# A two-layer trunk whose engines follow one list of steps: sample tile and its search first, the search in runs, key and value pages between projection tiles

### What does this kernel compute?

```python
def project(x, pos, norm_pre_l, w_in_l):
    h = rmsnorm(x, norm_pre_l)
    z = jnp.einsum('btd,de->bte', h, w_in_l)
    q, k, v, qi, ki, wi, ga, xb, gb, u, vc, gc = jnp.split(z, list(IN_OFFSETS), axis=-1)
...
def dsa_select(qi, wi, ki, pos_q, topk):
    s = jnp.einsum('bqhd,bld->bqhl', qi, ki).astype(jnp.float32) * IDX_DIM ** -0.5
    score = jnp.einsum('bqhl,bqh->bql', jax.nn.relu(s), wi.astype(jnp.float32))
    score = jnp.where(causal[None], score, NEG_INF)
    _, idx = lax.top_k(score, topk)
...
def attend_selected(q, ks, vs, valid):
    logits = jnp.einsum('bqhd,bqkhd->bqhk', q, ks).astype(jnp.float32) * HEAD_DIM ** -0.5
    logits = jnp.where(valid[:, :, None, :], logits, NEG_INF)
    p = jax.nn.softmax(logits, axis=-1).astype(vs.dtype)
    return jnp.einsum('bqhk,bqkhd->bqhd', p, vs)
...
    for l in range(DEPTH):
        ya = prompt_sparse_attention(q, k, v, qi, ki, wi)
        yb, pst = pool_mix(...)
        yc, _ = sgu_mix(...)
        xp = merge(xp, ya, yb, yc, ga, gb, gc, w_out[l], norm_post[l])
```

### What was edited?

One list, `ORDER`, now holds every step of a layer, and each engine walks that same list. The sample tile's qi, ki and q are projected first and its scores and search follow; the search is cut into runs (`("sel", first, end)`) with ropes, copies, the prompt scores and key steps between them, and so is the prompt search (`psel`) in two. Key and value steps are by pair of sequences (0 to 3, not by halves) and stand between projection tiles. The indexer keys come through the page ring, 16 DMAs for a group, and the ki weights have a place of their own in `zb`. Masks, exponentials and outputs go by pair. Prompt heads go two at a time, with four buffers of weights, and turn and value products come one pair later. The w_out products take one half of the columns for all tiles and then the other, and the next layer's first weights are requested ahead of the stores of x. The diff, cut to its core (the old lines of `_order` are left out):

```diff
 def _order():
+    s = []
+    def z(name, *tiles):
+        s.extend(("z", name, rt) for rt in tiles)
+    def rope(name, *tiles):
+        s.extend(("rope", name, rt) for rt in tiles)
+    def turned(name, *tiles):
+        s.extend(("T", name, rt) for rt in tiles)
+    def pi(i):
+        s.extend(("pi", i, h) for h in range(H))
+    z("qi", ST)
+    z("ki", ST)
+    rope("qi", ST)
+    rope("ki", ST)
+    z("qi", 0)
+    s.append(("norm", 4))
+    turned("qiT", ST)
+    turned("kiT", ST)
+    turned("whs", ST)
+    s.append(("x", 3))
+    z("q", ST)
+    rope("q", ST)
+    z("qi", 1)
+    s.append(("x", 4))
+    turned("qT", ST)
+    s.append(("queries",))
+    rope("qi", 0, 1)
+    for n in range(len(SI) + 1):
+        if n < len(SI):
+            s.append(("si", n))
+        if n > 0:
+            s.append(("hs", n - 1))
+            if n % PAIRS == 0:
+                s.append(("sc", n // PAIRS - 1))
+    s.append(("sel", 0, 3))
+    z("qi", 2, 3)
+    rope("qi", 2, 3)
+    z("ki", 0, 1, 2, 3)
+    s.append(("sel", 3, 6))
+    rope("ki", 0, 1, 2, 3)
+    s.append(("K", 0, 0))
+    z("q", 0)
+    s.append(("K", 0, 1))
+    turned("qiT", 0, 1, 2, 3)
+    turned("kiT", 0)
+    s.append(("sel", 6, 10))
+    z("q", 1)
+    s.append(("K", 0, 2))
+    z("q", 2)
+    s.append(("K", 0, 3))
+    z("q", 3)
+    rope("q", 0, 1, 2)
+    s.append(("sel", 10, 12))
+    rope("q", 3)
+    s.append(("K", 1, 0))
+    z("k", ST)
+    turned("qT", 0, 1, 2, 3)
+    turned("sgus", ST)
+    pi(1)
+    z("k", 0)
+    s += [("K", 1, 1), ("sel", 12, 14)]
+    pi(2)
+    z("k", 1)
+    s += [("sel", 14, 16), ("K", 1, 2)]
+    pi(3)
+    z("k", 2)
+    s.append(("K", 1, 3))
+    z("k", 3)
+    s.append(("sel", 16, 20))
+    rope("k", *RTO)
+    z("v", *RTO)
+    s.append(("sel", 20, 29))
+    turned("kT", *RTO)
+    z("ga", ST, 0)
+    s += [("sel", 29, BITS), ("take",)]
+    z("ga", 1, 2, 3)
+    s += [("snew", 0), ("snew", 1)]
+    z("gc", ST, 0)
+    s += [("mask", 0), ("exp", 0), ("mask", 1), ("exp", 1), ("psel", 0, 12)]
+    z("gc", 1)
+    s.append(("turn", 0, 0))
+    z("gc", 2)
+    s += [("turn", 0, 1), ("V", 0, 0)]
+    z("gc", 3)
+    s += [("turn", 0, 2), ("V", 0, 1)]
+    z("xg", ST)
+    s += [("turn", 0, 3), ("V", 0, 2)]
+    z("xg", 0)
+    s += [("turn", 0, 4), ("V", 0, 3), ("turn", 1, 0), ("V", 0, 4), ("od", 0)]
+    z("xg", 1)
+    s += [("turn", 1, 1), ("V", 1, 0), ("yo", 0), ("psel", 12, BITS), ("ptake",)]
+    z("xg", 2)
+    s.append(("K", 2, 0))
+    z("xg", 3)
+    s += [("turn", 1, 2), ("V", 1, 1)]
+    z("uv", ST)
+    s.append(("K", 2, 1))
+    z("uv", 0)
+    s += [("turn", 1, 3), ("V", 1, 2)]
+    z("uv", 1)
+    s += [("K", 2, 2), ("turn", 1, 4), ("V", 1, 3)]
+    z("uv", 2)
+    s += [("K", 2, 3), ("V", 1, 4), ("snew", 2), ("od", 1)]
+    z("uv", 3)
+    s += [("yo", 1), ("mask", 2), ("exp", 2)]
+    s += [("ln", rt) for rt in RTO]
+    s += [("ln root",), ("K", 3, 0), ("turn", 2, 0), ("ln scale", RTO[0])]
+        if i + 1 < len(RTO):
+            s.append(("ln scale", RTO[i + 1]))
+        s.append(("pool", rt))
+        if i == 2:
+            s += [("turn", 2, 1), ("V", 2, 0)]
+        s.append(("pool w", rt))
+    between = {0: [("K", 3, 1)], 1: [("turn", 2, 2), ("V", 2, 1)], 3: [("K", 3, 2)], 4: [("turn", 2, 3), ("V", 2, 2)],
+               5: [("K", 3, 3)], 6: [("turn", 2, 4), ("V", 2, 3), ("snew", 3)], 7: [("V", 2, 4), ("od", 2)],
+               8: [("yo", 2), ("mask", 3), ("exp", 3)], 9: [("turn", 3, 0)], 10: [("turn", 3, 1), ("V", 3, 0)],
+               11: [("turn", 3, 2), ("V", 3, 1)], 13: [("turn", 3, 3), ("V", 3, 2)],
+               14: [("turn", 3, 4), ("V", 3, 3)], 15: [("V", 3, 4), ("od", 3)]}
+    for m in range(len(HEADS) // 2 + 1):
+        two = (2 * m, 2 * m + 1)
+        if m < len(HEADS) // 2:
+            s += [("qk", n) for n in two] + [("hexp", n) for n in two]
+        s += between.get(m, [])
+        if m > 0:
+            before = [n - 2 for n in two]
+            s += [("pt", n) for n in before] + [("pv", n) for n in before]
+            if two[0] % H == 0:
+                s.append(("gate", two[0] // H - 1))
+    s.append(("yo", 3))
+    return s
...
+def _groups():
+    out, first = [], {}
+    for t in ORDER:
+        if t[0] == "si":
+            j, p = SI[t[1]]
+            if j < NCH and p % 2 == 0:
+                out.append(("ki", j, p))
+            first[t] = len(out) - 1
+        elif t[0] in ("K", "V") and t[2] < NCH:
+            first[t] = len(out)
+            out += [t + (u, par) for u in range(2) for par in range(2)]
+    return out, first
+GROUPS, GROUP = _groups()
+NG = len(GROUPS)
...
@@ -468,48 +562,38 @@
                     table[0:1, bass.ds(q, n)], engines=(mybir.EngineType.SP,), min_val=0, max_val=n_pool - 1,
                     skip_runtime_bounds_check_because="page_table names pages of the pool")[1]
-            def load_group(cache, l, nos, gi):
+            def load_indexer_keys(l, j, p, g):
                 for e in range(2):
-                    sp.dma_start(PG[2 * gi + e], cache[l, bass.ds(nos[e], 1), :, :].rearrange("o p n -> p (o n)"))\
-                        .then_inc(group_in[gi], 16)
+                    nos = page_nos((p + e) * 32 + j * 8, 8)
+                    for u in range(2):
+                        for par in range(2):
+                            for f in range(2):
+                                c0 = (u * 2 + f) * PAGE
+                                sp.dma_start(PG[2 * (g % 4) + e][par * HD:(par + 1) * HD, c0:c0 + PAGE],
+                                             kidx_t[l, bass.ds(nos[u * 4 + par * 2 + f], 1), :, :].rearrange("o d n -> (o d) n"))\
+                                    .then_inc(group_in[g % 4], 16)
+            def load_pages(cache, l, q, g):
+                nos = page_nos(q, 2)
+                for e in range(2):
+                    sp.dma_start(PG[2 * (g % 4) + e], cache[l, bass.ds(nos[e], 1), :, :].rearrange("o p n -> p (o n)"))\
+                        .then_inc(group_in[g % 4], 16)
             for l in range(DEPTH):
-                for pair in (2, 3, 0, 1):
-                    if l > 0 and pair == 2:
-
-                        sp.wait_ge(dve_full, dve_no(l - 1, "yo", 1) + 1)
-                    if l > 0 and pair == 0:
-
-                        sp.wait_ge(dve_full, dve_no(l - 1, "yT", 3, 1) + 1)
-
-                    for j in range(NCH):
-                        nos = page_nos(pair * 32 + j * 8, 8)
-                        for u in range(2):
-                            for par in range(2):
-                                for e in range(2):
-
-                                    c0 = j * 512 + (u * 2 + e) * PAGE
-                                    sp.dma_start(KX[pair][par * HD:(par + 1) * HD, c0:c0 + PAGE],
-                                                 kidx_t[l, bass.ds(nos[u * 4 + par * 2 + e], 1), :, :].rearrange("o d n -> (o d) n"))\
-                                        .then_inc(ki_in, 16)
-                for hf in range(2):
-                    for phase, cache in enumerate((k_pages_t, v_pages_n)):
-                        base = (l * 4 + hf * 2 + phase) * GPP
-                        nos = page_nos(hf * NPH, 8)
-                        for gi in range(4):
-                            if base > 0:
-                                sp.wait_ge(group_used, base - 3 + gi)
-                            load_group(cache, l, nos[2 * gi:2 * gi + 2], gi)
-                        with sp.Fori(1, GPP // 4) as m:
-                            nos = page_nos(m * 8 + hf * NPH, 8)
-                            for gi in range(4):
-                                sp.wait_ge(group_used, m * 4 + (base - 3 + gi))
-                                load_group(cache, l, nos[2 * gi:2 * gi + 2], gi)
+                for g, what in enumerate(GROUPS):
+                    if l * NG + g >= 4:
+                        sp.wait_ge(group_used, l * NG + g - 3)
+                    if what[0] == "ki":
+                        load_indexer_keys(l, what[1], what[2], g)
+                    else:
+                        cache = k_pages_t if what[0] == "K" else v_pages_n
+                        p, j, u, par = what[1:]
+                        load_pages(cache, l, p * 32 + j * 8 + u * 4 + par * 2, g)
                 sp.wait_ge(pvp_done, (l + 1) * len(HEADS))
-                sp.wait_ge(p_ready, (l + 1) * len(HEADS))
-                sp.wait_ge(dve_full, dve_no(l, "pt", len(HEADS) - 1) + 1)
+                sp.wait_ge(dve_full, dve_no(l, "yo", PAIRS - 1) + 1)
...
+            def load_kw(l):
+                src = w_in[l, :, KI0:KI0 + KIW].rearrange("(k p) n -> p k n", p=P)
+                for dst, k0, n in KWP:
+                    pool.dma_start(dst, src[:, k0:k0 + n, :]).then_inc(kw_in, 16)
...
+            def search_bits(first, end, m, parts, k, junk):
+                n = len(parts)
+                base = steps[0] - 4 * first
+                with dve.Fori(first, end) as i:
                     def own(ins, j):
```

(208 more changed lines are left out.)

777 lines of the change are left out of this document (331 added, 446 removed).

### What does the profiler show before the change?

The page is one execution under the profiler, slowest core; times in us unless marked ns, Lnnn a source line. Parts: engine busy times, 40 slices in busy tenths (PEclk is TensorE's granted clock), DMA queues, the critical chain, the costliest instruction groups (busy, mean ns, idle before and its releaser), DMA issues.

```text
span 1305.7 us, 19148 instructions
## 1 busy us (share of the span) xinstructions
PE 1167.5 (89%) x6050; PEld 606.8 (46%) x6050; DVE 711.7 (55%) x1953; ACT 251.6 (19%) x576; POOL 66.2 (5%) x110
## 2 busy tenths in 40 slices
PE   6999999978996788989989999999699877988895
PEld 3644344454444444555446434444444344545642
DVE  3434288898887343333334344888888862434321
ACT  3022311113111132112211232111031011312121
POOL 2100001010100000001001000000101000000000
PEclk9999999988996757679999999999899976579798
DMA  7333045653778726445245010655537687176210
GB/s 241 118 106 133 1 153 198 201 200 126 249 226 300 247 80 193 140 138 144 92 134 200 1 65 23 226 181 183 200 115 244 232 290 251 42 232 210 93 40 32
DMA packets 111550, 204.95 MB, mean 157 GB/s; under 512 B 14439, under 2 KB 31062, under 8 KB 111474
## 3 DMA queue, kind: packets, MB, share of 16 engines
q1 hardware_dynamic: 96178, 149.73, 35.0%
q0 software_dynamic: 15296, 54.20, 12.0%
HBM read 193.85 MB, written 10.14 MB: 156 GB/s over the span
## 4 chain that ended last, share of the span: by engine, by line
PE 48%; DVE 17%; issue 17%; DMA 10%; SPq 4%; DVEq 1%; ACT 1%; POOL 0%; ACTq 0%; POOLq 0%
PE bank L1252 13%; PE bank L1598 7%; DVE r L847 5%; SPq L474 4%; DMA pg<-in_cache_v_dram 4%; DMA pg<-in_cache_k_dram 4%; PE bank L1426 3%; PE bank L1233 3%; PE bank L1417 3%; PE bank L1504 3%; PE bank L1350 3%; PE bank L1490 2%; PE bank L1289 2%; DMA wr<-in_w_in_dram 2%; DVE sel_i L863 2%
## 5 line engine op out<-in xcount | busy, mean ns | idle before, releaser
L1252 PE MATMUL bank<-wr,ht 128*128 128x512 f32 (+3 forms) x1184 | 445.0, 532 | 1.9 <-ACT za L647 1.9
L1252 PEld LDWEIGHTS bank<-wr,ht 128*128 128x128 f32 (+1 forms) x1184 | 208.4, 190 | 219.5 <-issue 209.8
L847 DVE TENSOR_SCALAR_CACHE_REDUCE r<-r,sel_i 64x2112 bf16<-64x2112 f32 (+3 forms) x248 | 253.2, 1058 | 4.4
L1289 PE MATMUL bank<-pg,r 128*32 128x256 f32 x1024 | 83.3, 466 | 35.7 <-DMA pg<-in_cache_k_dram 35.7
L1598 PE MATMUL bank<-wr,ht 128*128 128x512 f32 x256 | 110.8, 593 | 0.0
L1350 PE MATMUL bank<-pg,rs 128*32 128x256 f32 x1024 | 73.6, 423 | 23.4 <-DMA pg<-in_cache_v_dram 22.9
L1233 PE MATMUL bank<-wr,ht 128*64 128x256 f32 (+1 forms) x640 | 77.7, 401 | 4.4 <-DMA wr<-in_w_in_dram 4.4
L1598 PEld LDWEIGHTS bank<-wr,ht 128*128 128x128 f32 x256 | 48.3, 190 | 60.1 <-issue 60.1
L948 DVE CUSTOM_DVE_ANT_0 r<-bank,r 128x256 f32<-128x256 f32 (+2 forms) x48 | 26.7, 557 | 87.9 <-PE bank L1417 87.9
L1289 PEld LDWEIGHTS bank<-pg,r 128*32 128x32 f32 x1024 | 34.8, 126 | 79.5 <-issue 69.6
L1417 PE MATMUL bank<-kt,qt 64*128 64x128 f32 (+3 forms) x128 | 68.8, 632 | 0.9 <-DVE sst L893 0.7
(11 more groups left out here) (231 smaller groups left out, 1222.8 us busy)
## 6 DMA issues: line engine op xcount, KB each, us to landing
pg<-in_cache_k_dram SPq DMA_DIRECT2D x256, 256.0 KB, 4.2
pg<-in_cache_v_dram SPq DMA_DIRECT2D x256, 256.0 KB, 3.9
wr<-in_w_in_dram POOLq DMA_DIRECT2D x14, 2048.0 KB, 9.6
wr<-in_w_out_dram POOLq DMA_DIRECT2D x4, 2048.0 KB, 10.3
r<-in_x_prompt_dram SPq DMA_DIRECT2D x8, 512.0 KB, 6.1
sh<-in_cache_kidx_dram SPq DMA_DIRECT2D x128, 32.0 KB, 2.2
gr<-in_cache_kidx_dram SPq DMA_DIRECT2D x128, 32.0 KB, 2.0
out_dram<-vt POOLq DMA_DIRECT2D x8, 256.0 KB, 2.7
```

The source lines that it names most:

```text
L847: ins = nc.vector.tensor_scalar(junk[i][0:m, 0:part.shape[1]], part, sc, None, ALU.is_ge, ALU.add, accum_out=CNT[0:m, i:i + 1])
L1252: mm = pe.matmul(b[0:m, 0:w], HT[:, k, rt * P:rt * P + m], W[n % 2][:, k, 0:w], start=(k == 0), stop=(k == KC - 1))
L1289: mm = pe.matmul(bk[r0:r0 + HW, u * 256:(u + 1) * 256], QBX[:, 2 * e + k, q0:q0 + HW], two[par][:, :, 2 * e + k, :], start=(k == 0), stop= ...
```

### How long did it take before?

| | before |
|---|---|
| median of 3 runs | 1307.2 us (1303.68 to 1315.29) |
| profiled execution | 1307.51 us, span 1305.7 us |
| TensorE matmul busy | 1167.5 us, 89% |
| VectorE busy | 711.7 us, 55% |
| ScalarE busy | 251.6 us, 19% |
| granted TensorE clock, mean | 0.885 |
| DMA | 204.95 MB, 157 GB/s over the span |
| pages of k and of v | 256 DMAs each of 256 KB |

### Faster or slower?

Change in run time: +6.8%.

The changed kernel took 1386.23 us (median of 10 runs, 1373.25 to 1394.46) against 1305.44 us (10 runs, 1286.85 to 1323.99): ratio 1.0677, 95% interval 1.0616 to 1.0737, so 6.8% slower. Some executions of a kernel are slower at a lower granted clock, and ratios are taken over the faster ones alone, here a mean of 1384.0 us after and 1296.3 us before, about 88 us apart (the medians of all runs are 81 us apart). The profiled execution took 1389.25 us, with a span of 1387.4 us.

The account below looks back on a forecast made before the run. The prediction took TensorE to set the end, with waits and clock to gain: 1307 - 50 (pages) - 9 (first weights) - 30 (clock) + 10 (new joints) = 1228 us, put at 1220 for denser heads, range 1140 to 1285.

Parts of the forecast that it names:

- fewer waits and a higher clock: Over both layers, page waits 50 us less, first-weight waits 9 us less, low-clock stretches 30 us less: 89 us gained.
- new joints: Search runs holding VectorE while TensorE wants a bank emptied, and indexer keys coming through the ring: 10 us more.
- denser heads: In the head stage, heads in pairs may give more than the summed 1228 us; likeliest time put at 1220 us.
- Indexer keys through the ring, and search runs that hold VectorE: Keys through the page ring, and search runs holding VectorE 3.5 us a step: 10 us more together.
- Pages dealt out between projection tiles: Page loads between projection tiles, where DMA share is far below 0.82: about 50 of 58.6 us of waits gone.
- The next layer's first weights, requested earlier: At the layer change, weights requested one half of w_out earlier: 9 us less of 9.57 us on the chain.
- Heads in pairs, so fewer gaps and a higher clock: Paired heads leave TensorE fewer gaps: 30 of 47 us less, for all low-clock stretches together, as an estimate.
- The forecast rival: TensorE stands behind each of 11 search runs a layer, 9 us each: about 1416 us; slower by over 1%: 0.07.

### Why was the prediction wrong?

The prediction was 1220 us, from 1140 to 1285, with a chance of 0.87 for a faster kernel: 89 us less by fewer waits and a higher clock, 10 us more by new joints, and a little less again for denser heads. The kernel took 1386.23 us, 6.8% longer, about 88 us.

The main cause of the slower kernel is the indexer keys. The change moved the scores of the sample tile from 126 us to 50 us of the first layer and sent their keys through the ring of page buffers, but left them as 128 small DMAs in each layer, issued by SyncE one every 0.65 us. TensorE waited 46.3 us for them, at a DMA share of 0.15 to 0.16 from 50 to 100 us, and worked at a lower clock in that stage, 0.75 in place of 0.96. With the keys brought by 2 DMAs a group instead of 16 the kernel took 1314.0 us in place of 1386.23: about 72 of the 88 us (0.0555 of 0.0677 in the ratio). The second cause is page numbers read two at a time behind each wait for a free group: read eight at a time, with nothing else altered, they gave 1362.74 us, some 24 to 27 us less. Both mended together gave 1298.25 us, ratio 0.9944 to the kernel before.

Even so mended the kernel is only 0.6% faster, far from the forecast: the waits for pages, which were to shrink from 58.6 to some 9 us, were still 76.6 us.

- **Indexer keys through the ring, and search runs that hold VectorE: put at 10 us more together.** This step failed. Keys and search stood in one small term without a working of its own, and the keys alone were about 72 us. The prediction did not ask when the keys were issued before and how long that took. The trace of before had it: from 4.8 us to the first page at 100.2 us SyncE did nothing but issue the first layer's keys. Scores at 50 us could not have had all of them with these 128 issues, in any ring; in the second layer they could (issued from 628 us on, 95 us of issuing end at 723, and the scores began at 731), but the ring held only half.
- **Pages dealt out between projection tiles: put at 50 us less, of 58.6 us of waits.** This step failed too, and in sign: the waits for pages rose to 92.6 us. Before, the first 16 page steps of a layer stood at least 7 us apart and hardly waited; the waits lay in two dense places. The change thinned those, but put key and value steps of different pairs 3 to 6 us apart elsewhere, on a ring that holds one step, with 0.47 us more of issue for three groups of each step's four. Reading the numbers by step took 14.7 us off these waits. The rest is left open; weight loads of 2 MB that fill the DMA engines just when the ring is empty (share 0.92 to 1.00 at four places, with 28.3 us of page waits) are the candidate that the trace shows.
- **The next layer's first weights, requested earlier: put at 9 us less.** The mechanism was right: TensorE does not wait there any more. The size was not: before, it had stood idle for 2.6 us there, since most of the 9.57 us on the chain passed while it was still at the output products. A piece on the chain is not the idle time that its removal gives back.
- **Heads in pairs, so fewer gaps and a higher clock: put at 30 us less, for all stretches of low clock.** The size came near in the head stage, but the mechanism did not hold, so that is luck. Its stretches before, with the busy times of TensorE first and its clock, DMA share and GB/s last:

```profile
437.00:587.00 150.00, 128.85 (x764) 75.05 (x762) 50.43 (x174) 31.14 (x87) 1.09 (x2) 0.67 0.47 155
...
1083.00:1223.00 140.00, 119.83 (x765) 70.33 (x764) 50.33 (x173) 31.43 (x88) 0.55 (x1) 0.71 0.51 167
```

  and after:

```profile
489.00:625.00 136.00, 109.21 (x699) 68.23 (x700) 45.83 (x163) 27.75 (x80) 3.39 (x5) 0.66 0.47 148
...
1171.00:1304.00 133.00, 105.41 (x703) 65.82 (x702) 46.50 (x166) 27.75 (x80) 0.58 (x1) 0.68 0.46 152
```

  The stage is 21 us shorter in the two layers together (290 to 269 us), with somewhat fewer products in it (699 for 764 in the first; 32 of them are a page step that the change moved ahead). The clock did not rise there (0.66 and 0.68 after 0.67 and 0.71), so the gain did not come from it. With the keys in 2 DMAs a group the same stage stood at 0.72 and 0.77; what sets its clock stays open. The clock was lost in a place that had been at 0.96, the score stage.
- **The forecast rival: slower, about 1416 us, if TensorE stands behind each search run.** The kernel was slower, and the time comes near, but not by this. The first layer's search did stretch, from 110 us (159.6 to 269.5) to 170 us (111.3 to 280.9), and TensorE worked beside it: none of its waits for VectorE is over 9 us in total.

The Trainium skill, page "Trainium Kernel Development and Optimization", section "Performance Expectations", calls matmul busy time a bad metric for how close a kernel is to its limit, because matmuls are pipelined. The runs here agree that it is no measure of the work, though by another reason, the clock: the same 6050 products were busy for 1172.2 us after the change at a mean clock of 0.862 and for 1131.0 us at 0.896 with the keys in fewer DMAs. What pipelining does to it no run here shows.

### What carries over to other kernels?

When a stage is moved ahead, look up in the trace when its transfers were issued, from first to last, and how far apart; issuing that a long head start had hidden becomes a wait as far as the head start no longer covers it. Count DMAs, and not only bytes: TensorE waiting for a DMA beside nearly idle DMA engines points to the queue that issues, and the rows of that queue settle it. A ring that holds exactly one step gives no more head start than one step, so what is loaded far ahead into a place of its own should not be moved into it without counting its refill.

### What did the runs show of the hardware?

In these runs a DMA with a page number read at run time took SyncE 0.47 us to issue where it went to 64 partitions (32 KB) and 0.33 us where it went to 128 (64 KB or 256 KB alike), with about 0.2 us more from one issue to the next. Half as many key DMAs, at the same bytes and the same 512-byte rows, cut a group from 11.7 to 5.2 us. Issued one by one, 32 KB DMAs moved only about 44 GB/s, while the same engines reached 326 to 380 GB/s with pages and weights. Reading page numbers took SyncE 0.47 us for two and 0.52 us for eight, so four readings of two took 1.9 us where one of eight took 0.5.

The Trainium skill, page "DMA: Bandwidth & Descriptors", section "Rules for kernel authors", advises coalescing small transfers, since under 64 KB one pays mostly overhead. The runs agree: with key DMAs of 32, 64 and 256 KB the kernel took 1386.23, 1317.1 and 1314.0 us.
